# Adding squares on GpSimd ahead of the partition sums of three normalisations

## What was changed

GpSimd adds the seven later tiles of squares onto the first, one after the other as ScalarE makes them (`add_squares`), for `Fss` and for `L1ss`; each add waits for the one before. TensorE then sums the one tile over the partitions (`norm_of_sum`). For `L0ns`, GpSimd adds the two tiles of each head, and TensorE makes four matmuls in place of eight. The norm ahead of layer 0 and the head sums of layer 1 stay as they are. In GpSimd's program the new adds stand behind the stores of layer 0's states and ahead of the memset of `qz`.

```diff
--- before.py
+++ after.py
@@ -409,6 +409,8 @@
         v_chain = sem("v_chain")
         a_chain = sem("a_chain")
         sq_ready = sem("sq_ready")
+        sq_added = sem("sq_added")
+        osq_added = sem("osq_added")
         inv_ready = sem("inv_ready")
         h_ready = sem("h_ready")
         rbc_ready = sem("rbc_ready")
@@ -778,8 +780,22 @@
                 gp.wait_ge(*copied(f"L0us{b}a"))
                 gp.wait_ge(*copied(f"L0us{b}b"))
                 gp.dma_start(S_s[0, b].rearrange("h k v -> k h v"), Ss[b]).then_inc(S_stored, 16)
+            for h in range(GH):
+                gp.wait_ge(osq_ready, h + 1)
+                gp.tensor_tensor(sq0[:, 2 * h, :], sq0[:, 2 * h, :], sq0[:, 2 * h + 1, :], ALU.add).then_inc(osq_added, 1)
+
+            def add_squares(i):
+
+                for kt in range(1, KT):
+                    gp.wait_ge(sq_ready, KT * i + kt + 1)
+                    n = (KT - 1) * (i - 1) + kt
+                    gp.tensor_tensor(hT[:, 0, :], hT[:, 0, :], hT[:, kt, :], ALU.add).then_inc(sq_added, 1)
+                    gp.wait_ge(sq_added, n)
+
+            add_squares(1)
             gp.wait_ge(S_stored, S_DONE)
             gp.wait_ge(prompt_S_stored, 16)
+            add_squares(2)
 
 
             def load_C(b):
@@ -934,6 +950,13 @@
                 for tt in range(2):
                     pe.transpose(bk[:, tt:tt + 1], rbc[0:1, 1, tt * P:(tt + 1) * P], ident[0:1, 0:1])
                 end(pe.transpose(bk[0:STACK, 2:3], rbx[:, :], ident[0:1, 0:1]), name)
+
+            def norm_of_sum(i, name):
+
+                bk = begin(name)
+                pe.wait_ge(sq_added, (KT - 1) * i)
+                end(pe.matmul(bk[:, 0:T], ones[:, :], hT[:, 0, :], start=True, stop=True), name)
+                normed[0] = i // 2
 
             def norm(i, name):
 
@@ -1215,9 +1238,9 @@
 
             r_tile("L0", 4)
             bk = begin("L0ns")
-            for g in range(8):
-                pe.wait_ge(osq_ready, g // 2 + 1)
-                mm = pe.matmul(bk[0:MH, 0:T], head_col[:, g // 2, :], sq0[:, g, :], start=(g == 0), stop=(g == 7))
+            for h in range(GH):
+                pe.wait_ge(osq_added, h + 1)
+                mm = pe.matmul(bk[0:MH, 0:T], head_col[:, h, :], sq0[:, 2 * h, :], start=(h == 0), stop=(h == GH - 1))
             end(mm, "L0ns")
             r_tile("L0", 5)
             pe.wait_ge(f_ready, 1)
@@ -1243,7 +1266,7 @@
                                        kt == 0, kt == KT - 1)
                         end(mm, name)
                         if c == 0 and x == "g" and m == 0:
-                            norm(1, "Fss")
+                            norm_of_sum(1, "Fss")
                             normed[0] = None
             for c in range(D // COLS):
                 banks = [begin(f"Fw{2 * c + m}") for m in range(2)]
@@ -1263,7 +1286,7 @@
 
 
             qk_tile("L1", "q", 0)
-            norm(2, "L1ss")
+            norm_of_sum(2, "L1ss")
             for m in range(1, 4):
                 qk_tile("L1", "q", m)
             norm_tok(2, "L1rt")
```

## What the kernel has to compute

```python
def rms_norm(x, g):
    y = x * lax.rsqrt(jnp.mean(x * x, axis=-1, keepdims=True) + EPS)
    return y * g

# layer 0: gated linear attention, 4 heads of width 256
o, S_T = gla_recurrence(q, k, v, log_a, S0)
o = rms_norm(o, g_norm)                  # over the 256 values of a head
x = x + (silu(r) * o) @ w_out
x = x + swiglu(rms_norm(x, norm_ffn[0]), w_gu, w_down)
# layer 1: mLSTM, 8 heads
x = x + mlstm_mixer(rms_norm(x, norm_mix[1]), ...)
x = x + moe_swiglu(rms_norm(x, norm_ffn[1]), ...)   # the top 2 of 8 experts, 3584 wide
y = rms_norm(x, norm_final)
```

## Where the time went without the edit

| | |
|---|---|
| time, median of three (us) | 1630.19 |
| time of the profiled execution (us) | 1628.53 |
| its span (us) | 1626.7 |
| PE busy | 1599.3 us, 98% |
| DVE busy | 1191.3 us, 73% |
| ACT busy | 983.0 us, 60% |
| POOL busy | 126.3 us, 8% |
| chain that ended last | PE 96%, DVE 2%, ACT 1% |
| granted TensorE clock, mean | 0.991 |

### Its profile

One profiled execution on the slowest core, in us unless ns is written; L12 is line 12 of the kernel. 1 busy time (PEld: TensorE's weight loads), 2 busy tenths in 40 slices (PEclk: granted clock), 3 DMA queues, 4 the chain that ended last, 5 costly groups with the idle time before them and its releaser, 6 DMA issues.

```text
span 1626.7 us, 22871 instructions
## 1 busy us (share of the span) xinstructions
PE 1599.3 (98%) x8548; PEld 1239.3 (76%) x8548; DVE 1191.3 (73%) x1168; ACT 983.0 (60%) x847; POOL 126.3 (8%) x173
## 2 busy tenths in 40 slices
PE   8999999999999999999999999999999999999997
PEld 6985799999998877677677677677677677777765
DVE  5633456654655544888888888888888888888888
ACT  5513343332532425777777777777777777778776
POOL 2011000000103222200000000000000000000010
PEclk9999999999999999999999999999999999999999
DMA  8445345455443264999999999999999999999993
GB/s 241 144 143 181 130 135 177 158 160 175 150 129 104 66 110 162 346 371 371 379 373 366 377 374 366 381 369 370 381 370 362 385 369 360 389 374 353 393 367 153
DMA packets 234519, 449.98 MB, mean 277 GB/s; under 512 B 16988, under 2 KB 83600, under 8 KB 234464
## 3 DMA queue, kind: packets, MB, share of 16 engines
q1 hardware_dynamic: 226208, 422.98, 73.3%
q0 software_dynamic: 7632, 24.54, 5.4%
q10 hardware_dynamic: 624, 1.70, 0.3%
HBM read 434.62 MB, written 14.57 MB: 276 GB/s over the span
## 4 chain that ended last, share of the span: by engine, by line
PE 96%; DVE 2%; ACT 1%; issue 1%; POOL 0%; DVEq 0%; POOLq 0%
PE bank L958 26%; PE bank L960 26%; PE bank L959 25%; PE bank L952 7%; PE bank L1534 1%; PE bank L1048 1%; PE bank L1204 1%; PE bank L1134 1%; PE bank L943 1%; PE bank L1157 1%; PE bank L1170 1%; PE bank L1146 1%; PE bank L1468 0%; PE bank L1125 0%; PE bank L925 0%
## 5 line engine op out<-in xcount | busy, mean ns | idle before, releaser
L2507 DVE TENSOR_TENSOR w_lo<-ring,w_hi 128x2048 fp32r<-128x2048 f32 x337 | 770.9, 2289 | 122.1 <-ACT w_hi L1863 120.1
L1863 ACT ACTIVATE w_hi<-ring 128x2048 fp32r<-128x2048 f32 x337 | 645.4, 1918 | 224.5 <-PE bank L960 224.4
L958 PE MATMUL bank<-w_hi,xg_hi 128*96 128x512 f32 x896 | 355.6, 397 | 0.9 <-DVE xg_lo L2517 0.9
L960 PE MATMUL bank<-w_hi,xg_lo 128*96 128x512 f32 x896 | 354.0, 395 | 0.0
L959 PE MATMUL bank<-w_lo,xg_hi 128*96 128x512 f32 x896 | 351.6, 392 | 0.0
L958 PE MATMUL bank<-work_split 128*128 128x288 f32 (+2 forms) x840 | 245.9, 293 | 2.2 <-DVE work L1955 2.2
L960 PEld LDWEIGHTS bank<-w_hi,xg_lo 128*96 128x96 f32 x896 | 144.3, 161 | 62.8
L958 PEld LDWEIGHTS bank<-w_hi,xg_hi 128*96 128x96 f32 x896 | 144.5, 161 | 61.3 <-DVE w_lo L2507 2.3
L959 PEld LDWEIGHTS bank<-w_lo,xg_hi 128*96 128x96 f32 x896 | 145.0, 162 | 60.1
L959 PE MATMUL bank<-work_split 128*128 128x288 f32 x648 | 190.1, 293 | 0.0
L960 PE MATMUL bank<-work_split,ring_lo 128*128 128x288 f32 x648 | 190.1, 293 | 0.0
(11 more groups left out here) (427 smaller groups left out, 1813.5 us busy)
## 6 DMA issues: line engine op xcount, KB each, us to landing
ring<-in_moe_w_gu_dram SPq DMA_DIRECT2D x225, 1024.0 KB, 6.4
ring<-in_moe_w_down_dram SPq DMA_DIRECT2D x112, 1024.0 KB, 6.4
ring<-in_ffn_w_gu_dram SPq DMA_DIRECT2D x22, 1024.0 KB, 5.1
ring<-in_gla_w_in_dram SPq DMA_DIRECT2D x12, 1024.0 KB, 9.2
ring<-in_mlstm_w_in_dram SPq DMA_DIRECT2D x12, 1024.0 KB, 5.2
ring<-in_ffn_w_down_dram SPq DMA_DIRECT2D x8, 1024.0 KB, 5.2
out_dram<-work POOLq DMA_DIRECT2D x9, 512.0 KB, 3.3
ring<-in_gla_w_out_dram SPq DMA_DIRECT2D x4, 1024.0 KB, 5.2
```

The lines of the kernel that those rows point to most:

```text
L958: pe.matmul(out, w_hi_, x_hi, start=first, stop=False, skip_group_check=True)
L960: return pe.matmul(out, w_lo_, x_hi, start=False, stop=last, skip_group_check=True)
L1863: ac.activation(w_hi[:, j % SPLIT, :], src, ACT.Copy).then_inc(whi_ready, 1)
L2507: ve.tensor_tensor(w_lo[:, j % SPLIT, :], src, w_hi[:, j % SPLIT, :].bitcast(F32), ALU.subtract)\
```

## Expected

TensorE was taken to bound the kernel where the change acts: 8.4 us of passes removed less 1.9 us of waits for GpSimd gives 6.5 us, nearly all kept, so 1624.0 us, range 1620.0 to 1628.5 us.

## Timing with the edit

New time over old: 0.9964, so close to no change.

The changed kernel takes 1626.28 us (median of 8 runs, 1622.33 to 1627.16) against 1630.6 us before (8 runs, 1628.58 to 1634.13). The ratio is 0.9964 with a 95% interval of 0.9952 to 0.9977, which is 3.8 to 7.8 us less, 5.9 us at its middle; the medians differ by 4.3 us. The profiled executions took 1623.09 us (span 1621.2) after and 1628.53 us (span 1626.7) before.

A forecast was written before the change was run, and what follows sets the result against it.

The forecast's parts named there:

- a norm would lose 3.2 us of passes and the head sum 2.0 us: TensorE's sums: fourteen fewer passes at each of two norms save 3.2 us each, half the head sum 2.0, together 8.4.
- GpSimd's adds take 0.8 us: GpSimd's added work: each add of 128x288 takes about 0.8 us, with 0.1 us between.
- TensorE would not wait at the head sum: Head sum: four GpSimd adds end near 155.6 us, before TensorE comes at 156.59, so no wait.
- The margin of 1 us: Head sum: GpSimd's four adds were to end near 155.6 us, with TensorE coming at 156.59.
- TensorE would lose 0.5 us to GpSimd at the dense mixer's norm and 1.4 us at layer 1's: Both norms: adds end near 209.9 and 422.9 us, TensorE is free at 209.63 and 421.78; 1.9 us comes off the saving.
- the memset behind the adds would still be in time: Queries' tile: its memset moves behind the last adds, to about 425 us, before VectorE needs it near 428.
- nearly all kept: Whole kernel: the net 6.5 us stays nearly whole, since later stages, the expert loop included, only start earlier.
- VectorE waits for the sums and not TensorE for VectorE: Where the change acts: VectorE waits for TensorE's sums, so matmul time removed should come off the end.
- The danger named: GpSimd adds beside busy VectorE and ScalarE take 2.5 us; time about 1635 us; slower by over 0.3% had chance 0.06.

## Looking back

### Why the prediction was right, and the step of it that failed

Main cause. TensorE's queue sets the time, and the change takes 36 passes of 0.23 to 0.25 us out of it, net of what it then waits for GpSimd. On TensorE the head sum went from 3.98 to 2.04 us, the dense mixer's norm from 3.80 to 0.94 us and layer 1's norm from 3.79 to 1.82 us, 6.8 us together. That passes here count was shown the other way round: with each sum made twice over, which adds 11.6 us on TensorE, the kernel took 11.6 us more by its ratio (8.2 to 14.8). The measured gain was 5.9 us by the ratio (3.8 to 7.8), 4.3 us by the medians. The granted clock does not explain it: runs with a mean clock of 0.989, 0.990 and 0.991 took 1626.0, 1623.1 and 1622.3 us on average with the change, and 1630.9, 1630.0 and 1628.7 us without it (the latter timed with the experiments).

- That a norm would lose 3.2 us of passes and the head sum 2.0 us held: 2.04 us were left of the head sum, and a norm's sum, 3.66 us before, took 0.34 us from its start to the next matmul's (208.54 to 208.88 us).
- That GpSimd's adds take 0.8 us held: 787 to 796 ns each at the head sum, 792 to 812 ns at the dense mixer's norm. That TensorE would not wait at the head sum held too, but not for the reason given, that the four adds end before TensorE comes. In the changed kernel the fourth add ended at 157.34 us and TensorE came at 156.98 us; it takes the heads one after another, and the fourth was added before its turn. The margin of 1 us that was counted on came from a profile in which the gate tile ahead of the sum took 5.76 us at a granted clock of 0.70; at full clock it takes 4.08 us. Here the outcome was in part luck.
- That TensorE would lose 0.5 us to GpSimd at the dense mixer's norm and 1.4 us at layer 1's held to about 0.2 us: it idled 0.31 and 1.19 us by the rows. By the starts of its matmuls, which follow each other by 0.13 us there, it lost 0.47 and 1.35 us.
- That the memset behind the adds would still be in time held: it ended at 420.66 us, and VectorE first needed it at 423.48 us.
- That the 6.5 us would be "nearly all kept", since later stages only start earlier, failed in layer 1. The reason given, that VectorE waits for the sums and not TensorE for VectorE, was true before by a margin of only 0.60 us, VectorE's wait for that sum. Once the sum came earlier than that, VectorE was still splitting weights; its chain started 5.08 us earlier than before and TensorE's 6.37. TensorE then waited 0.76 us for a bank that VectorE had not yet read, and the 37.02 us from the gates to the query weights became 38.08 us. Half of the 1.97 us at this norm was given back. So the three sums gave 6.8 us where 6.5 us was counted, and about 5.7 us were kept. The forecast of 1624.0 us was 2.3 us below the measured 1626.28 us; what the 1.1 us do not account for lies within the scatter from run to run of the same kernel (1622.3 to 1627.2 us).
- Two runs show that this is VectorE and not the wait for GpSimd. With each norm's sum moved one tile later there was no wait for GpSimd, yet TensorE waited 0.54 and 1.65 us for VectorE in layer 1, and the ratio to the kernel before was 0.9963, against 0.9964 for the change itself. With two of VectorE's reads of key tiles moved ahead of its scans, the stretch from the gates to the query weights was 37.23 us, without a wait; the total (ratio 0.9968, 0.9957 to 0.9979) is too coarse to show this.
- The danger named, that GpSimd would slow to 2.5 us an add beside VectorE and make the kernel slower, did not come about: the slowest add took 1.12 us, and it was an early one that TensorE was not yet waiting for.

With GpSimd's adds for the head sum alone the kernel was 1.0 us below the one before, with 2.8 less to 0.7 more; with the two norms alone 3.9 us (2.3 to 5.4). The share of the head sum is thus read from its stretch of TensorE's timeline, and the total does not resolve it.

Not settled: which of the small shifts between 472 and 650 us of the two profiles belong to the change. The changed kernel is 5.3 us ahead at 472 us, 8.7 us at 569 us and 5.7 us at the first expert matmul (times of the profile before); in this stretch the clock fell in part at other places in one profile than in the other.

### What to carry to other kernels

Time taken from the engine that sets the pace is kept only as far as the next engine's slack reaches: before counting a saving in full, look at how long the consumer waited for that result (here 0.60 us against 1.97 us saved) and at the order in which it frees what comes next. A chain of adds on an idle engine costs the pacing engine only what follows the last input, so count the adds behind the last input and not their sum. For effects of 0.1%, compare stretches of the trace at full clock, which agreed to 0.1 us between runs, and not totals.

### What the runs showed of the hardware

VectorE and GpSimd slowed each other. Ahead of layer 1's norm VectorE makes six splits of 128x288 from two operands; before they ran alone, after they ran beside GpSimd's adds. VectorE before, then VectorE and GpSimd after:

```profile
411.88 2.66 DVE L1955 SCALAR_TENSOR_TENSOR work_split<-xT,par,work_split 128x288 fp32r<-128x288 f32 x6
```

```profile
407.48 4.32 DVE L1978 SCALAR_TENSOR_TENSOR work_split<-xT,par,work_split 128x288 fp32r<-128x288 f32 x6
```

```profile
407.96 3.09 POOL L792 TENSOR_TENSOR hT<-hT 128x288 f32<-128x288 f32 x3 [199.57 <-ACT hT L1642]
```

The six took 4.32 us in place of 2.66: three of them 1.06 to 1.07 us each and the others about 0.51 us, as all six took before. And three adds took 3.09 us, one up to 1123 ns, where those at the dense mixer's norm took 792 to 812 ns. This cost nothing here: VectorE still waited 0.25 us for the next residual tile. The Trainium skill, in "SBUF — State Buffer", section "Who interferes with whom", says that a VectorE instruction with two inputs in SBUF contends with a GpSimd instruction that reads SBUF, and calls the port pair that they share an exclusive lock. The trace agrees: VectorE's splits started 0.98 us apart in the middle of that stretch, about the length of an add and no longer the 0.43 us of before.

TensorE's granted clock fell at changing places of the two mixers while the records show it busy: before the change it was 0.70 over 150.83 to 156.59 us, a mean of the two levels of 2.4 and 1.2 GHz, after 10.83 us in which TensorE was busy without a gap, on small matmuls of 32 to 256 columns. In the changed kernel work of the same kind kept it busy without a gap for 12.90 us (140.00 to 152.90 us), and over the gate tile behind it the clock was 1.00. The fall made the tile 1.7 us longer than in the changed kernel (5.76 against 4.08 us), nearly as much as the whole saving at the head sum.
